# Ten of 32 mixture experts change to blocks of 64 rows with the rows stationary, and the early weight loads rotate over three sets of buffers

**Profile.** How to read it: one execution, slowest core, us unless ns; L and a number is a source line. 1 busy time by engine, 2 the same in 40 slices (tenths; PEclk the granted TensorE clock), 3 DMA queues, 4 the chain that set the end, 5 groups by cost and what they waited for, 6 DMA issues and landing times.

```text
span 1367.1 us, 37883 instructions
## 1 busy us (share of the span) xinstructions
PE 1252.5 (92%) x16358; PEld 940.5 (69%) x16358; DVE 429.6 (31%) x893; ACT 332.5 (24%) x771; POOL 226.6 (17%) x318
## 2 busy tenths in 40 slices
PE   4999999998999999999998599999999888889894
PEld 2554444446565676666666498999899788888894
DVE  2422412025554464464435631111121111111110
ACT  3431111034444454544443000000000000000000
POOL 1220010103322222211201211111111111111111
PEclk9999999999999999999999799999999999999998
DMA  8611111141201210201126749999999999999992
GB/s 333 236 54 39 70 63 40 45 164 55 79 16 63 79 63 17 79 30 43 70 78 264 315 141 344 359 370 379 371 369 383 381 378 379 383 382 381 383 381 89
DMA packets 44433, 278.48 MB, mean 204 GB/s; under 512 B 9832, under 2 KB 14952, under 8 KB 31548
## 3 DMA queue, kind: packets, MB, share of 16 engines
q1 hardware_dynamic: 36368, 253.75, 47.9%
q0 software_dynamic: 6400, 17.84, 5.5%
q10 hardware_dynamic: 1584, 5.77, 1.2%
HBM read 251.01 MB, written 30.48 MB: 206 GB/s over the span
## 4 chain that ended last, share of the span: by engine, by line
PE 66%; DMA 20%; issue 6%; DVE 2%; ACT 2%; POOL 2%; SPq 1%; POOLq 0%; ACTq 0%; DVEq 0%
DMA arena<-in_w 18%; PE psum L1029 17%; PE psum L1092 15%; PE psum L932 7%; PE psum L1118 6%; PE psum L975 5%; PE psum L1007 3%; PE psum L987 2%; PE psum L806 2%; PE psum L877 2%; PE psum L821 2%; PE psum L1128 1%; PE psum L1083 1%; POOL small L1490 1%; PE psum L918 1%
## 5 line engine op out<-in xcount | busy, mean ns | idle before, releaser
L1092 PE MATMUL psum<-arena 128*64 128x80 f32 (+1 forms) x8192 | 316.1, 238 | 18.7 <-DMA arena<-in_w 15.1
L1092 PEld LDWEIGHTS psum<-arena 128*64 128x64 f32 x8192 | 304.5, 137 | 30.2 <-DMA arena<-in_w 18.3
L1029 PE MATMUL psum<-arena 128*128 128x512 f32 (+1 forms) x576 | 240.6, 576 | 1.7 <-DMA arena<-in_w_in 1.7
L1029 PEld LDWEIGHTS psum<-arena 128*128 128x128 f32 x576 | 108.9, 191 | 125.0 <-issue 124.5
L1118 PE MATMUL psum<-arena 128*64 128x80 f32 (+1 forms) x4096 | 157.6, 238 | 25.8 <-DMA arena<-in_w 20.9
L1118 PEld LDWEIGHTS psum<-arena 128*64 128x64 f32 x4096 | 152.7, 138 | 29.1 <-issue 16.7
L1447 ACT ACTIVATE arena<-psum,slot_gate 96x1024 f32<-96x1024 f32 x32 | 35.5, 1110 | 391.1 <-PE psum L1128 391.1
L932 PE MATMUL psum<-arena 128*128 128x512 f32 x288 | 127.0, 594 | 1.8 <-DVE arena L1923 1.0
L932 PEld LDWEIGHTS psum<-arena 128*128 128x128 f32 x288 | 53.3, 190 | 63.2 <-issue 61.6
L1376 ACT ACTIVATE arena<-psum 16x128 f32<-16x128 f32 (+4 forms) x172 | 57.5, 398 | 128.0 <-PE psum L987 128.0
L1488 POOL TENSOR_SCALAR small<-small 128x2 f32<-128x2 f32 (+4 forms) x44 | 9.5, 216 | 454.5 <-DVE small L1671 163.9
(11 more groups left out here) (232 smaller groups left out, 1256.2 us busy)
## 6 DMA issues: line engine op xcount, KB each, us to landing
arena<-in_w SPq DMA_DIRECT2D x96, 2048.0 KB, 25.5
z_rows<-arena SPq DMA_DIRECT2D x27, 256.0 KB, 2.0
arena<-z_rows SPq DMA_DIRECT2D x9, 768.0 KB, 5.5
arena<-in_w_in SPq DMA_DIRECT2D x3, 2048.0 KB, 21.0
arena<-in_x_rows ACTq DMA_DIRECT2D x9, 512.0 KB, 4.4
arena<-in_xT_rows SPq DMA_DIRECT2D x9, 512.0 KB, 13.8
arena<-in_x_rows SPq DMA_DIRECT2D x9, 512.0 KB, 6.3
arena<-in_w_out SPq DMA_DIRECT2D x1, 4096.0 KB, 14.6
```

The costliest lines, as they stand in the source:

```text
L1029: ins = pe.matmul(o[:, 0:w], xT[n][:, k, :], w_in[:, at_ + k * w:at_ + (k + 1) * w], start=(k == 0), stop=(k == KD - 1))
L1092: ins = pe.matmul(o[c:c + CT, j * EB:j * EB + rows], w[:, k, j * P + c:j * P + c + CT], x[:, k, 0:rows], start=(k == 0), stop=(k == KD - 1))
```

**Timings so far.**

| what | value |
|---|---|
| time, median of 3 runs | 1364.0 us (1362.51 to 1366.79) |
| the profiled execution: its time, its span | 1368.84 us, 1367.1 us |
| TensorE matmul busy | 1252.5 us (92%) |
| TensorE weight load busy | 940.5 us (69%) |
| VectorE, ScalarE, GpSimd busy | 429.6, 332.5, 226.6 us |
| granted TensorE clock, mean | 0.979 |
| loads of expert weights | 96 of 2048 KB |
| DMA queue of those loads | 253.75 MB, 47.9% of 16 engines |

**Task.**

```python
D_MODEL, N_EXPERTS, TOP_K, EXPERT_FF = 1024, 32, 2, 512
def moe(h, lp):
    xf = h.reshape(t, d)
    expert, gate = hier_route(xf, lp)              # two experts and two gates for each token
    ...                                            # rows sorted by expert, padded blocks xs, expert blk_e of each
    def expert_block(args):
        xb, e = args
        return (jax.nn.silu(xb @ lp['w1'][e]) * (xb @ lp['w3'][e])) @ lp['w2'][e]
    ys = lax.map(expert_block, (xs, blk_e))
    return zeros.at[tok_sorted].add(ys[dest] * g_sorted[:, None])

x = x + einsum('blm,md->bld', mix, lp['w_out'])
x = x + moe(rms_norm(x, lp['g_ffn']), lp)
```

**Modification.** Blocks have 96, 80 or 64 rows by position (CAPS). The ten experts with the fewest rows take the blocks of 64: seven of them at positions 3 to 9, right behind the three fixed ones, and three at the end. In these blocks the transposed rows are the stationary operand and the weights move, 256 columns (w1, w3) or 512 columns (w2) in each of two column tiles. The hidden rows are transposed by two matmuls before w2, and the output leaves the w2 product in row form, so there is no copy to yT and no transposing back; ScalarE scales it in two halves. The weight sets are 0, 1, 2 in turn for positions 0 to 9, sets 1 and 2 in turn for 10 to 28, then 0, 2, 1. Ahead of the experts, the last tile's normalised rows are scaled on ScalarE and no longer on GpSimd, their store and that of the tile's output are issued on the SyncE queue ahead of the load of w3 of expert 2, and the load of w2 of expert 2 waits for the first gather; the clearing of the gather buffers is gone. The gather of an expert always asks for 96 slots. Loops are partly unrolled.

```diff
-BIG = 8
-SETS = 2
+CAPS = [EB] * 3 + [ET] * 7 + [EB] * 5 + [EL] * 14 + [ET] * 3
+SETS = [p % 3 for p in range(10)] + [1 + p % 2 for p in range(10, 29)] + [0, 2, 1]
...
+def before_it(p):
+    return max([-1] + [q for q in range(p) if SETS[q] == SETS[p]])
...
-        def load_ups(eng, p, s, between):
-            row, free = weights_row(eng, p), ahead(eng, p - (SETS - 1))
+        def load_ups(eng, p, s, free, between):
+            row, free = weights_row(eng, p), ahead(eng, free)
             eng.wait_ge(h1_full, free)
...
-            wait_full(sp_, ("o1", NT - 1))
+            wait_read(sp_, ("o1", NT - 1))
+            sp_.dma_start(O["y"][(NT - 1) * P:NT * P, :], xres).then_inc(x1_last, 16)
+            sp_.wait_ge(xn_ok, NT)
+            sp_.dma_start(xn_dram[(NT - 1) * P:NT * P, :], xn).then_inc(xn_last, 16)
             load_part(sp_, w3s[2], "w3", 2 * P, w3_in[2])
+            sp_.wait_ge(xe_in[0], 16)
             load_part(sp_, w2s[2], "w2", 2 * P, w2_in[2])
...
+            def load_turn(p):
+                def between():
+                    if p > FIRST:
+                        load_down(sp_, p - 1, SETS[p - 1], before_it(p - 1) + 1)
+                load_ups(sp_, p, SETS[p], before_it(p) + 1, between)
...
+            def up_by_tokens(o, w, x):
+                for k in range(KD):
+                    for i, c in enumerate((0, CT)):
+                        ins = pe.matmul(o[c:c + CT, 0:FT], x[:, k, 0:ET], w[:, k, i * FT:(i + 1) * FT],
+                                        start=(k == 0), stop=(k == KD - 1))
+                return ins
...
+            def hidden_back(b):
+                pe.wait_ge(hh_ok, b + 1)
...
+                for i in range(2):
+                    ins = pe.transpose(bank(6)[:, i * P:(i + 1) * P], h_row[:, i * P:(i + 1) * P], ident[:])
+                ins.then_inc(ht_full, 1)
+            def down_by_tokens(w, b, arrived, count):
+                pe.wait_ge(arrived, count)
+                pe.wait_ge(ht_ok, tiled(b))
+                for k in range(KF):
+                    at_ = (k % 2) * P + (k // 2) * ET
+                    for i, c in enumerate((0, CT)):
+                        ins = pe.matmul(bank(4)[c:c + CT], hT[:, at_:at_ + ET], w2s[w][:, k, i * BANK:(i + 1) * BANK],
+                                        start=(k == 0), stop=(k == KF - 1))
+                ins.then_inc(yT_full, 1)
...
-                        act.dma_start(O["y"][(NT - 1) * P:NT * P, :], xres).then_inc(x1_last, 16)
-                        act.wait_ge(xn_ok, NT)
-                        act.dma_start(xn_dram[(NT - 1) * P:NT * P, :], xn).then_inc(xn_last, 16)
+                        act.activation(xn, xres, ACT.Copy, scale=rs_x).then_inc(xn_ok, 1)
...
+            def y_take_by_tokens(s, b, col, out_sem, count):
+                act.wait_ge(yT_full, b + 1)
+                act.wait_ge(out_sem, count)
+                act.activation(ye[s][0:ET, 0:BANK], bank(4)[0:ET], ACT.Copy, scale=gate_col(col)[0:ET])
+                act.activation(ye[s][0:ET, BANK:], bank(4)[CT:CT + ET], ACT.Copy,
+                               scale=gate_hi[CT:CT + ET, bass.ds(col, 1)]).then_inc(y_read, 1)
```

More of the change, by code:

```diff
@@ L60 @@
 EL = 80
+ET = 64
 FIRST = 3
-BIG = 8
-SETS = 2
+CAPS = [EB] * 3 + [ET] * 7 + [EB] * 5 + [EL] * 14 + [ET] * 3
+SETS = [p % 3 for p in range(10)] + [1 + p % 2 for p in range(10, 29)] + [0, 2, 1]
+EARLY, LATE = CAPS.index(ET), len(CAPS) - CAPS[::-1].index(EL)
+LOOPS = ((11, 15), (15, 29))
 CT = 64
-MAX_OVER = 2 * TOKENS // (EL + 1)
+FT = FF // 2
+MAX_OVER = 27
 NBLK = NE + MAX_OVER
@@ L144, in score_start, with by_tokens, tiled, loads_of @@
     return 0 if n == 0 or w <= BANK else (BANK - w // 2 if w <= 2 * BANK else (3 * BANK - w) // 2)
+def by_tokens(b):
+    return CAPS[b] == ET
+def tiled(b):
+    return sum(by_tokens(p) for p in range(b + 1))
+def before_it(p):
+    return max([-1] + [q for q in range(p) if SETS[q] == SETS[p]])
+def loads_of(p):
+    return 16 * sum(SETS[q] == SETS[p] for q in range(p + 1))
 def units(n):
@@ L384, in build @@
         yT = A(KD, EB)
+        h_row = A(FT)
         assert A.at <= w_out_at
@@ L431, in build @@
         b_route = tiny(NG + NE)
+        gate_hi = tiny(NE)
         fills, ring_used = pe_fills()
@@ L487, in build @@
         r_exp, order_ok, over_ok, over_tab = sem("route_exps"), sem("order_ready"), sem("overflow_ready"), sem("overflow_tables")
-        w1_in, w3_in, w2_in = [[sem(f"expert_{w}_{i}_in") for i in range(SETS + 1)] for w in ("w1", "w3", "w2")]
-        xe_clear = sem("xe_cleared")
+        w1_in, w3_in, w2_in = [[sem(f"expert_{w}_{i}_in") for i in range(3)] for w in ("w1", "w3", "w2")]
         xe_in = [sem(f"xe{i}_in") for i in range(2)]
@@ L495, in build @@
         y_full, y_read = sem("y_full"), sem("y_read")
+        ht_full, ht_ok = sem("hT_full"), sem("hT_ready")
         yT_full, yT_ok = sem("yT_full"), sem("yT_ready")
@@ L577, in load_ups, with load_down @@
             load_part(eng, w3s[s], "w3", row, w3_in[s])
-        def load_down(eng, p, s):
-            row, free = weights_row(eng, p), ahead(eng, p - (SETS - 1))
+        def load_down(eng, p, s, free):
+            row, free = weights_row(eng, p), ahead(eng, free)
             eng.wait_ge(yT_full, free)
@@ L764, in _ @@
             sp_.wait_ge(order_ok, 1)
-            load_ups(sp_, FIRST, set_of(FIRST), lambda: None)
-            with sp_.Fori(0, (NE - FIRST - 1) // 2) as j:
-                for i in range(2):
-                    p = 2 * j + FIRST + 1 + i
-                    load_ups(sp_, p, set_of(FIRST + 1 + i), lambda: load_down(sp_, p - 1, set_of(FIRST + i)))
-            load_down(sp_, NE - 1, set_of(NE - 1))
+            def load_turn(p):
[3 more added lines that the diff above has]
+                load_ups(sp_, p, SETS[p], before_it(p) + 1, between)
+            for p in range(FIRST, 13):
+                load_turn(p)
+            with sp_.Fori(0, (29 - 13) // 2) as j:
+                for i in range(2):
+                    p = 2 * j + 13 + i
+                    load_ups(sp_, p, SETS[13 + i], p - 1, lambda: load_down(sp_, p - 1, SETS[12 + i], p - 2))
+            for p in range(29, NE):
+                load_turn(p)
+            load_down(sp_, NE - 1, SETS[NE - 1], before_it(NE - 1) + 1)
             sp_.wait_ge(yT_full, NE)
@@ L931, in step @@
                             ranks_ahead()
+                            step(("xna", NT - 1))
                         ins = pe.matmul(o, mixT[:, k, :], w_out[:, k, lo:lo + BANK], start=(k == 0), stop=(k == KD - 1))
@@ L1049, in _ @@
                     for key in filler(n, h):
-                        step(key)
+                        if key != ("xna", NT - 1):
+                            step(key)
                     if now and unit_at(n, h) is not None:
@@ L1075, in _, with gather_transposes @@
             pe.wait_ge(tab_ok, 1)
-            def gather_transposes(s, b, arrived, count):
+            def gather_transposes(s, b, arrived, count, rows):
                 pe.wait_ge(arrived, count)
@@ L1082, in gather_transposes @@
                 for k in range(KD):
-                    ins = pe.transpose(bank(0, 2)[:, k * P:k * P + EB], xe[s][0:EB, k * P:(k + 1) * P],
-                                       ident[0:EB, 0:EB])
+                    ins = pe.transpose(bank(0, 2)[:, k * P:k * P + rows], xe[s][0:rows, k * P:(k + 1) * P],
+                                       ident[0:rows, 0:rows])
                 ins.then_inc(xeT_full, 1)
@@ L1100, in hidden_1 @@
                 pe.wait_ge(u_ok, b)
-                up(bank(2), w1s[w], xeT[s], rows).then_inc(h1_full, 1)
+                ins = up_by_tokens(bank(2), w1s[w], xeT[s]) if rows == ET else up(bank(2), w1s[w], xeT[s], rows)
+                ins.then_inc(h1_full, 1)
             def hidden_3(w, s, b, arrived, count, rows):
@@ L1106, in hidden_3 @@
                 pe.wait_ge(hh_ok, b)
-                up(bank(3), w3s[w], xeT[s], rows).then_inc(h3_full, 1)
+                ins = up_by_tokens(bank(3), w3s[w], xeT[s]) if rows == ET else up(bank(3), w3s[w], xeT[s], rows)
+                ins.then_inc(h3_full, 1)
+            def hidden_back(b):
+                pe.wait_ge(hh_ok, b + 1)
+                pe.wait_ge(y_read, EARLY if b < LATE else LATE)
+                if tiled(b) > 1:
+                    pe.wait_ge(ht_ok, tiled(b) - 1)
+                for i in range(2):
[10 more added lines that the diff above has]
+                ins.then_inc(yT_full, 1)
             def down(w, b, arrived, count, rows):
@@ L1121, in down, with turn_back @@
                 ins.then_inc(yT_full, 1)
-            def turn_back(b):
-                pe.wait_ge(yT_ok, b + 1)
+            def turn_back(b, lag):
+                pe.wait_ge(yT_ok, b + 1 - lag)
                 pe.wait_ge(y_read, b)
@@ L1129, in turn_back @@
                 ins.then_inc(y_full, 1)
-            def expert(p, rows, j=None):
-                b = p if j is None else p + 2 * j
[L1134 to L1142, removed]
```

(179 more changed lines are left out.)

7 lines of the change are left out of this document (3 added, 4 removed).

**Predicted.** The prediction took weight transfers to bound the kernel from about 820 us. Its terms, 17 (earlier loads) + 4 (higher rate) + 4 (ahead of the experts) + 3 (end), gave 28 us, so 1336 us, 80% between 1326 and 1349.

**Effect.** The edit hardly moved the run time (-0.44%).

The changed kernel takes 1361.6 us (median of 16 runs, 1356.1 to 1365.0) beside 1365.7 us for the kernel before (16 runs): 4.2 us less by the medians, or 0.3%. The recorded ratio is 0.9956, 95% interval 0.9943 to 0.9968, which would be 6 us; it is not the quotient of the medians (0.9969). The forecast was 28 us. The profiled execution took 1364.67 us, with a span of 1362.9 us.

The account below looks back on a forecast made before the run.

Parts of the forecast that it names:

- The loads then follow each other about 6 us apart, one expert's time (17 to 18 us) ahead of before: Weight loads from expert 3 on: with set 0 free they wait for expert 0, not expert 1; taken as 17 us.
- the upper bound: 1349 us, in case the order arrives late or 96-row blocks with two sets stall the queue again, losing much lead.
- The bound: From about 820 us the weight transfers bound the kernel, filling the DMA engines at 384 GB/s while TensorE idles 8 us in 60.
- An earlier start, 17 us: Expert 3's first loads wait for expert 0's products (791.5, about 797.7), not expert 1's (803.0, about 814): 17 us.
- 4 us from a higher rate: With a deeper lead, the stretch at 342 GB/s should rise towards 380: another 4 us.
- 4 us ahead of the experts: Last store of normalised rows, 11.85 us among weight loads, becomes short when put ahead of them; routing tables then limit: about 4 us.
- 3 us at the end: Behind the last load, the short block drops the copy and transposes back and should have shorter matmuls: about 3 us.
- Faster matmuls count only through the buffers they free: In the transfer-bound part from about 820 us, only earlier weight loads or vanished bytes move the end; no size given.
- The rival: One of the ten blocks has over 64 rows; an extra block runs unoverlapped behind the last expert, some 45 us; small chance.

**Why the prediction was wrong.**

**The main cause of the outcome.** The change brings about 19 us and gives 13 to 15 of them back, because TensorE's loop over the experts 15 to 28 came to lie badly across the blocks in which instructions are fetched. With the head of that loop moved to the start of a block of 256 instructions and nothing else changed, the changed kernel took 1348.2 us in place of 1361.6; with the head of its loop moved to slot 208 of such a block, the kernel before took 1418.6 us in place of 1366.95. The body of this loop, alike in both kernels, holds about 1,620 instructions (two experts with 384 matmuls and 384 weight loads each, transposes and waits), 6.3 blocks of 256. From slot 0 it touches 7 blocks, from slot 208 or 215 it touches 8. Seven blocks that stay in TensorE's instruction memory, and eight that don't always, fit all the runs: with the head at slot 0 there is no pair of gaps in any of three kernels, with it at slot 208 or near 215 there are five pairs and three. But both bad places also lie close to the end of a block, and no run tells that apart from the count of blocks. What is shown is that the place of the head decides.

The Trainium skill, "Runtime: NRT & Kernel Launch", section "Instruction fetch mechanics", gives TensorE 128 KiB of instruction memory, 2,048 instructions, refilled in blocks of 16 KiB or 256 instructions. The traces agree with the block (27 fetches carry 0.44 MB; 22 matmuls with their loads run from slot 208 to the stall), and a size of eight blocks goes with the kernel before, which fetches nothing from 1060 to 1300 us while its loop goes round; no run measures the size itself. The same section of the Trainium skill says: "A taken branch whose target isn't in the current 2-page window forces a DMA fetch of the target page before execution can continue". The stall at the loop's head agrees with the fetch; the two-page window doesn't fit a loop of seven blocks that goes round without one fetch, and there the measurement decides.

**The step that failed** is "The loads then follow each other about 6 us apart, one expert's time (17 to 18 us) ahead of before", taken to hold to the end. It treated the lead, the time by which the loads land earlier than in the kernel before, as a thing that only buffers and bytes could change, and TensorE as an engine with slack. TensorE did have some 7 us idle in 60, but it lost 10.9, 10.6 and 7.6 us in three pairs of stalls, with the granted clock at its lower level of 1.2 GHz for 10 to 14 us around each. While it stood still no buffer came free and no load was issued (none between 1098.4 and 1118.8 us at the first pair), so each pair used up some of the lead. At the first, five loads were outstanding (issued and not yet landed) and kept the DMA engines mostly busy (a share of 0.83 from 1104 to 1117 us); at the second four; at the third only two, and the queue of the weight loads carried nothing from 1239.6 to 1247.1 us. In all, 8.9 MB less arrived from 1060 to 1300 us than before. None of the reasons given for the upper bound was this one.

**The bound** was named rightly: with the stalls gone the transfers run at 376 to 385 GB/s from 1060 to 1300 us, and the end follows the last load by 17.4 us.

**An earlier start, 17 us:** the first load of expert 3 was issued at 789.4 us in place of 803.2, its w3 at 795.5 in place of 814.6, w1 of expert 4 at 800.9 in place of 821.2, of which 3.2 us are the earlier start of the experts. As a mechanism it held. In the end's time it was worth 12.2 us (1360.4 us with two sets against 1348.2 with three, the loop moved in both), so 17 was too much.

**4 us from a higher rate:** the rate from 820 to 860 us rose from 342 to 369 GB/s, but nothing of it reached the end. With the loop moved, the loads landed 19.7 us earlier than in the kernel before at w3 of expert 3, 24.0 us at w2 of expert 12 and 18.4 us at the last load. The gain was there for a while and was gone again; why it shrank, no run shows. In the sum this term should have been nothing.

**4 us ahead of the experts and 3 us at the end:** 3.2 us and 3.2 us. The first is the start of the first w1 product, 781.1 us in place of 784.3; it lay between 778.0 and 780.8 us in the other three traces with the same code ahead of it, so it is known to about 3 us only. The second is the distance from the last landing to the end of the span, 17.1 us (1345.8 to 1362.9) in place of 20.3 us (1346.8 to 1367.1).

**"Faster matmuls count only through the buffers they free"** was right as a sentence, and its weight was missed. The shorter blocks left the sum of 28 us without a term of their own, yet without them (three sets, the loop moved, blocks of 80) the kernel took 1370.6 us and was slower than before. They let TensorE catch up with the loads before the rotation falls back to two sets. With blocks of 80 rows in their place, what the prediction gave as a reason for its upper bound did happen: the queue ran dry at the 96-row blocks with two sets, from 956.4 to 970.1 us.

**The sum** of the terms as measured is 12.2 + 3.2 + 3.2 = 18.6 us, and the kernel with the loop moved is 18.75 us faster than before (1366.95 to 1348.2). That they meet so closely is luck: the terms are known to a few us, and the kernel with the loop moved has four runs only, with an interval of 3 us to either side. The stalls cost 13.4 us by the two medians (1361.6 to 1348.2, whose runs were not taken side by side) or 14.6 us (18.75 less the 4.2 us of the measured change); the two recorded ratios (0.9956 and 0.9883) would give 10. **The rival**, an extra block for an expert with over 64 rows, did not happen: the chain ends with the w2 product of the last block and its scatter, and the span ends 17.1 us behind the last load.

**What to carry to other kernels.**

Whoever unrolls or adds code in front of a loop moves the loop. When the body is close to what the engine's instruction memory holds (here 6.3 blocks of 256), compare the instruction fetches in a late window before and after, and pin the loop's head (to slot 0 in the runs here); a pair of gaps at the loop's head put down to "issue", with a few matmuls between them, is the sign. And in a kernel bound by transfers the prefetch depth is set by the shallowest rotation that follows: a third set early on paid here only where shorter blocks let TensorE catch up before the rotation narrowed.

**What was not expected of the hardware.**

The place of a loop's code alone made the same kernel 52 us slower (1366.95 to 1418.6 us), and with each pair of gaps nine blocks of 16 KB came, the whole body, and not one or two. The stall is much longer than the fetch: blocks took 0.9 to 2.2 us in their packets, TensorE stood still for 3.0 to 6.8 us in each half of a pair, in the changed kernel and in the kernel before with its loop moved, save one second half of 1.97 us. And TensorE's granted clock was 0.50, 1.2 GHz, from 1104 to 1117 us, where it had been 1.00 before the pair of gaps that begins at 1099.4 us and was 1.00 again from 1118 us.
